# Two-layer hybrid model: block transposes on VectorE in the triangular doubling of the delta-rule layer

### What is the reference?

```python
def gated_deltanet(h, w_in, conv_w, a_log, dt_bias, o_gain, w_out):
...
    kk = jnp.einsum('bhnid,bhnjd->bhnij', kc, kc)
    A = jnp.where(strict, kk * dec * bc[..., :, None], 0.0)
    lhs = A + jnp.eye(C, dtype=jnp.float32)
    rhs = jnp.concatenate([kc * (bc * jnp.exp(gc))[..., None], vc * bc[..., None]], axis=-1)
    sol = lax.linalg.triangular_solve(lhs, rhs, left_side=True, lower=True, unit_diagonal=True)
...
```

### What does the change do?

Behind levels 1 and 2 (`n` = 8 to 23) VectorE now writes `d_in` from `d_tr` with one transpose instruction per head, which turns each 32x32 block in its place. TensorE's turns and ScalarE's copies are left out for these 16. They stay for the first form of the inverse (`n` below 8) and behind level 3 (`n` = 24 to 31). `x_of` of levels 2 and 3 waits for a new semaphore, `blocks_turned`, and the counts of the old one are renumbered.

```diff
--- before.py
+++ after.py
@@ -358,9 +358,9 @@
         o_raw = kn_all
         dn = {n: sem("dn_" + n) for n in (
             "tap", "conv", "sq", "ssq", "root", "inv", "gate", "bq", "bk", "row", "diff", "kn", "qn", "vt", "vt_out",
-            "kk", "qq", "kt", "kt_out", "dec", "erow", "at", "qk", "qd", "raw", "negexp", "fixed", "two", "rows", "bg", "bgt",
+            "kk", "kt", "kt_out", "dec", "erow", "at", "qk", "qd", "raw", "negexp", "fixed", "rows", "bg", "bgt",
             "pair", "clear", "x", "x_out", "dd", "d", "t", "d_in", "ks", "r", "u", "u_out", "o", "o_out", "s_up", "s_new",
-            "osq", "osum", "row_used", "oroot", "ohi", "olo", "oinv", "onorm", "ospread", "zero", "pads", "bgt_out", "eg", "ot", "block", "low", "v_last", "rows8", "unit", "from")}
+            "osq", "osum", "row_used", "oroot", "ohi", "olo", "oinv", "onorm", "ospread", "zero", "blocks_turned", "bgt_out", "eg", "ot", "block", "low", "v_last", "rows8", "unit", "from")}
         block = ctx.enter_context(nc.Block())
         def chunk(name, u, q):
             return u * PER[name] + (FIRST[name] + q)
@@ -1457,6 +1457,9 @@
         SPLIT_AT = (3, 6)
         LOW_SPLITS = (8, 12, 16, 20, 24, 30)
         ROW_PLACE = ((6, 256), (6, 128), (6, 0), (4, 0), (2, 0), (1, 0), (0, 0))
+
+        def turn_no(n):
+            return n if n < DNH else n - 2 * DNH
 
         def sub_row(k):
             b, at = ROW_PLACE[k - 1]
@@ -1627,7 +1630,10 @@
                 if n < 2 * DNH:
                     pe.wait_ge(dn["d"], n - DNH + 1)
                 else:
-                    pe.wait_ge(dn["d_in"], n - DNH + 1)
+                    if n < 4 * DNH:
+                        pe.wait_ge(dn["blocks_turned"], n - 2 * DNH + 1)
+                    else:
+                        pe.wait_ge(dn["d_in"], turn_no(n - DNH) + 1)
                 wait(pe, dn["x_out"], n - DNH - 1)
                 part = part_of(n)
                 for c in range(NC):
@@ -1660,7 +1666,7 @@
 
             def turn(n):
                 pe.wait_ge(dn["d"], n + 1)
-                wait(pe, dn["d_in"], n - 1)
+                wait(pe, dn["d_in"], turn_no(n) - 1)
                 if n == 1:
                     pe.wait_ge(dn["gate"], 2)
                 for c in range(NC):
@@ -1678,7 +1684,7 @@
                     if i < LEVELS * DNH:
                         x_of(i)
                 if n == LEVELS * DNH:
-                    pe.wait_ge(dn["d_in"], (LEVELS - 1) * DNH)
+                    pe.wait_ge(dn["d_in"], 2 * DNH)
                     keep_clock(6, 4)
                 for i in two:
                     if DNH <= i - 2 < LEVELS * DNH:
@@ -1687,7 +1693,7 @@
                     if TURN_FIRST + i - DNH < DNH:
                         turn(TURN_FIRST + i - DNH)
                 for i in two:
-                    if DNH <= i - 4 < (LEVELS - 1) * DNH:
+                    if 3 * DNH <= i - 4 < 4 * DNH:
                         turn(i - 4)
                 for i in two:
                     if turn_at(i) is not None:
@@ -1933,11 +1939,12 @@
                     split_after(act, split_hi, "w_dn_gate", split_of[n], 0)
                 if n == 3:
                     last_value()
-                act.wait_ge(dn["t"], n + 1)
-                src, dst = by_chunk(bank[4 + n % 2][0:C, 0:TP]), by_chunk((d_in if n >= DNH else d_tr)[:, n % DNH, :])
-                if n >= DNH:
-                    src, dst = lower(src, n // DNH), lower(dst, n // DNH)
-                nc.scalar.activation(dst, src, ACT.Copy).then_inc(dn["d_in"], 1)
+                if n < DNH or n >= 3 * DNH:
+                    act.wait_ge(dn["t"], turn_no(n) + 1)
+                    src, dst = by_chunk(bank[4 + n % 2][0:C, 0:TP]), by_chunk((d_in if n >= DNH else d_tr)[:, n % DNH, :])
+                    if n >= DNH:
+                        src, dst = lower(src, n // DNH), lower(dst, n // DNH)
+                    nc.scalar.activation(dst, src, ACT.Copy).then_inc(dn["d_in"], 1)
                 if turn_at(n + 3) is not None:
                     value_copy(turn_at(n + 3))
             gate_silu(DNH - 1)
@@ -2122,6 +2129,10 @@
                     else:
                         nc.vector.tensor_tensor(upper(by_chunk(d_tr[:, k % DNH, :]), lv), upper(by_chunk(d_tr[:, k % DNH, :]), lv),
                                                 upper(by_chunk(bank[2 + k % 2][0:C, 0:TP]), lv), ALU.subtract).then_inc(dn["d"], 1)
+            def turned_blocks(k):
+                if DNH <= k < 3 * DNH:
+                    dve.wait_ge(dn["d"], k + 1)
+                    nc.vector.transpose(d_in[:, k % DNH, :], d_tr[:, k % DNH, :]).then_inc(dn["blocks_turned"], 1)
             for n in range(DNH, LEVELS * DNH + 2, 2):
                 masked(n)
                 masked(n + 1)
@@ -2130,6 +2141,8 @@
                         expand(TURN_FIRST + 1 + i - DNH)
                 subtracted(n)
                 subtracted(n + 1)
+                turned_blocks(n - 2)
+                turned_blocks(n - 1)
                 if n in LOW_SPLITS:
                     split_after(dve, split_lo, "w_dn_gate", LOW_SPLITS.index(n), 0)
             for c in range(NC):
```

### What does the profiler show before the change?

The page is one execution under the profiler, slowest core; times in us unless marked ns, Lnnn a source line. Parts: engine busy times, 40 slices in busy tenths (PEclk is TensorE's granted clock), DMA queues, the critical chain, the costliest instruction groups (busy, mean ns, idle before and its releaser), DMA issues.

```text
span 1167.4 us, 25209 instructions
## 1 busy us (share of the span) xinstructions
PE 1121.7 (96%) x9418; PEld 1028.7 (88%) x9418; DVE 807.6 (69%) x1557; ACT 708.4 (61%) x1455; POOL 70.4 (6%) x80
## 2 busy tenths in 40 slices
PE   5999999999999989999899999999999999999997
PEld 5888888899999979989898899999877999789985
DVE  4888894777775457887545567887466666857676
ACT  6777765565654447975435466666345778546653
POOL 0000000011210000002000001111000000000000
PEclk9999999899999989999999999999999999999999
DMA  7433334155556525450211426655654545444431
GB/s 254 146 108 108 123 111 129 60 173 177 173 149 181 153 81 181 147 170 19 70 54 36 135 69 208 221 183 192 210 168 138 185 136 204 139 159 139 133 127 54
DMA packets 48432, 163.59 MB, mean 140 GB/s; under 512 B 5376, under 2 KB 7808, under 8 KB 47840
## 3 DMA queue, kind: packets, MB, share of 16 engines
q1 hardware_dynamic: 48352, 162.49, 43.6%
HBM read 161.42 MB, written 1.05 MB: 139 GB/s over the span
## 4 chain that ended last, share of the span: by engine, by line
PE 82%; DVE 9%; ACT 5%; issue 2%; DMA 1%; SPq 0%; DVEq 0%; ACTq 0%
PE banks L407 19%; PE banks L408 18%; PE banks L409 18%; PE banks L2264 4%; PE banks L2265 4%; PE banks L2266 4%; DVE w_lo L390 2%; PE banks L883 2%; ACT w_hi L385 2%; PE banks L861 1%; PE banks L846 1%; PE banks L550 1%; PE banks L843 1%; DVE m L583 1%; PE banks L1669 1%
## 5 line engine op out<-in xcount | busy, mean ns | idle before, releaser
L390 DVE TENSOR_TENSOR w_lo<-raw,w_hi 128x1024 fp32r<-128x1024 f32 (+5 forms) x318 | 368.8, 1163 | 151.6 <-ACT w_hi L385 149.6
L407 PE MATMUL banks<-x_hi,w_hi 128*128 128x272 f32 (+2 forms) x1496 | 441.2, 295 | 5.7 <-DVE x_lo L563 1.9
L408 PE MATMUL banks<-x_lo,w_hi 128*128 128x272 f32 (+2 forms) x1496 | 429.6, 287 | 0.2 <-issue 0.2
L409 PE MATMUL banks<-x_hi,w_lo 128*128 128x272 f32 (+2 forms) x1496 | 428.0, 286 | 0.0
L385 ACT ACTIVATE w_hi<-raw 128x1024 fp32r<-128x1024 f32 (+5 forms) x318 | 310.3, 980 | 96.4 <-PE banks L409 59.4
L407 PEld LDWEIGHTS banks<-x_hi,w_hi 128*128 128x128 f32 x1496 | 283.0, 189 | 17.0 <-issue 7.7
L408 PEld LDWEIGHTS banks<-x_lo,w_hi 128*128 128x128 f32 x1496 | 283.4, 189 | 0.7 <-issue 0.5
L409 PEld LDWEIGHTS banks<-x_hi,w_lo 128*128 128x128 f32 x1496 | 283.3, 189 | 0.0
L1445 POOL TENSOR_TENSOR hid<-g_e,u_y 128x272 f32<-128x272 f32 (+1 forms) x44 | 49.4, 1124 | 529.6 <-ACT g_e L1389 529.6
L1415 DVE SCALAR_TENSOR_TENSOR g_y<-banks,par,g_y 128x271 f32<-128x271 f32 (+1 forms) x88 | 43.3, 492 | 44.6 <-ACT u_y L1382 39.0
L993 ACT ACTIVATE p_e<-s_m,mx 128x128 f32<-128x128 f32 (+3 forms) x112 | 47.7, 428 | 31.3 <-DVE mx L1136 24.7
(11 more groups left out here) (359 smaller groups left out, 1964.7 us busy)
## 6 DMA issues: line engine op xcount, KB each, us to landing
raw<-w_up SPq DMA_DIRECT2D x88, 512.0 KB, 4.7
raw<-w_attn SPq DMA_DIRECT2D x32, 512.0 KB, 4.4
raw<-w_dn SPq DMA_DIRECT2D x24, 512.0 KB, 3.7
raw<-w_moba SPq DMA_DIRECT2D x24, 512.0 KB, 3.6
raw<-w_down SPq DMA_DIRECT2D x22, 512.0 KB, 4.3
raw<-w_down SPq DMA_DIRECT2D x16, 384.0 KB, 3.2
raw<-w_mla SPq DMA_DIRECT2D x16, 384.0 KB, 3.2
raw<-w_down SPq DMA_DIRECT2D x16, 320.0 KB, 3.2
```

The costliest lines, as they stand in the source:

```text
L390: nc.vector.tensor_tensor(w_lo[:, at, 0:wd], raw[:, at, 0:wd], w_hi[:, at, 0:wd].bitcast(F32), ALU.subtract).then_inc(lo_done, 1)
L407: nc.tensor.matmul(dst, hi, src[0][:, k, c0:c1], start=first, stop=False)
L408: nc.tensor.matmul(dst, hi, src[1][:, k, c0:c1], start=False, stop=False)
L409: return nc.tensor.matmul(dst, lo, src[0][:, k, c0:c1], start=False, stop=last)
```

### What were the times without the change?

| | |
|---|---|
| time, median of 3 runs | 1170.0 us (1168.88 to 1172.2) |
| profiled execution: time, span | 1169.17 us, 1167.4 us |
| TensorE busy | 1121.7 us, 96% of the span |
| VectorE busy | 807.6 us, 69% |
| ScalarE busy | 708.4 us, 61% |
| chain that ended last | TensorE 82%, VectorE 9%, ScalarE 5% |
| granted TensorE clock | 0.99 |

### What did the forecast say?

The prediction took TensorE to bound the kernel where the change acts. Turns removed -5.0 us, late VectorE +0.5 and stalls +0.3 gave about -4.2 us, so 1165.8 us, between 1163.3 and 1169.5.

### What happened to the run time?

New time over old: 0.9966, so close to no change.

The changed kernel takes 1165.77 us (median of 21 runs, 1163.1 to 1170.65) where the kernel before takes 1169.94 us (21 runs, 1167.37 to 1175.28): ratio 0.9966, 95% interval 0.9956 to 0.9976, so 0.34% or about 4 us faster. Its profiled execution took 1165.63 us, its span is 1163.8 us against 1167.4 us.

The account below looks back on a forecast made before the run.

Parts of the forecast that it names:

- the three terms of the sum: Change in kernel time: -5.0 us for turns removed, +0.5 us for late VectorE, +0.3 us for TensorE's own stalls.
- The turns' price: TensorE, eight steps of the doubling: six turns per step stand in the chain for 0.63 us, 5.0 us removed in all.
- The two terms that were taken back: Eight steps of the doubling: 0.5 us lost where VectorE comes late, 0.3 us lost to growing TensorE stalls.
- steps in which VectorE comes late: Steps of the doubling with a weight split on VectorE: 0.5 us of the gain is lost there.
- longer stalls: TensorE in the doubling: its own stalls may grow as small products follow more densely, counted as 0.3 us lost.
- The unknown: VectorE's 96x288 transpose, for which no row stood: estimated at 0.35 to 0.45 us each from a product of 0.448 us.
- The sum put VectorE at 18.7 us: VectorE in the eight steps: 8 x 1.03 + 4 x 1.21 + 14 x 0.40 = 18.7 us, just under TensorE's 19.3 us.
- break-even at 0.8 us a transpose: VectorE in the eight steps: at 0.8 us for each transpose the change would neither gain nor lose.
- The strongest way to slower: VectorE: a transpose takes 1.0 us or more, so it needs 27.1 us, kernel about 1173 us; slower overall 0.08.

### Why was the prediction right, and which terms were mis-sized?

**The outcome.** The forecast was 1165.8 us, about 4.2 us less, and the change measured 1165.77 us, 4.2 us less by the medians (ratio 0.9966, 0.9956 to 0.9976). The main cause is the one named: TensorE, which sets the end of every step of the doubling, no longer does 48 turns. The same kernel with only those turns put back, into banks that nobody reads, took 1171.99 us, ratio 1.001 (0.9996 to 1.0025) to the kernel before; the whole gain went with them. The path was right; the three terms of the sum were each off, and their errors cancelled.

**The turns' price was too high.** The forecast took 0.63 us for the six turns of a step, 5.0 us for the eight steps of `n` = 12 to 27 (two heads each), from the row of the chain. The chain gives overlapping time to one of two neighbours. Before the change a step had 0.63 us of turns and 0.33 us for the three value turns behind them, after it 0.46 us for the value turns alone: 0.63 + 0.33 - 0.46 = 0.50 us is what it gets back. The starts say nearly the same: the turns of one step before began at 582.28 us and the next instruction at 582.81 us, 0.53 us later. Three of the eight steps have no value turns; there a gate tile follows, 0.15 us in the chain before and 0.33 us after, and 0.63 + 0.15 - 0.33 = 0.45 us comes back. In all that is 3.9 us, not 5.0.

**What a stall costs is more than its row.** These are instructions of TensorE in the kernel before, from the timeline of 565 to 584.2 us, first undisturbed and then with a stall:

```profile
571.10 0.57 PE L1641 MATMUL banks<-d_in,a_tr 32*32 32x32 f32 x36
571.50 0.62 PE L1658 MATMUL banks<-d_tr,x_st 32*32 32x32 f32 x36
...
573.78 0.50 PE L1641 MATMUL banks<-d_in,a_tr 32*32 32x32 f32 x29
575.06 0.28 PE L1641 MATMUL banks<-d_in,a_tr 32*32 32x32 f32 x7 [0.77 <-issue]
575.18 0.57 PE L1658 MATMUL banks<-d_tr,x_st 32*32 32x32 f32 x36
```

The products of `update` (L1658) start 0.40 us behind those of `x_of` (L1641) undisturbed, and 1.40 us with the stall: the row says 0.77 us and the step loses 1.00 us. By the same measure the stalls of 0.24 and 0.73 us cost 0.52 and 0.92 us, together 2.44 us, and the one stall of 1.59 us in the changed kernel costs 1.86 us. With these costs off, the eight steps go from 21.90 to 18.62 us (us per step, start to start):

| `n` of the step | 12 | 14 | 16 | 18 | 20 | 22 | 24 | 26 |
|---|---|---|---|---|---|---|---|---|
| before | 2.30 | 2.98 | 2.69 | 2.68 | 3.00 | 2.59 | 2.79 | 2.87 |
| changed | 1.90 | 2.49 | 2.43 | 2.22 | 2.48 | 2.40 | 2.33 | 2.37 |

**The two terms that were taken back.** In five of the steps the difference is the 0.46 to 0.52 us of the turns. In the steps of `n` = 12, 16 and 22 it is 0.40, 0.26 and 0.19 us, so 0.6 us is given back where 0.5 us was forecast for steps in which VectorE comes late. With the transposes left out, 0.38 us of it returned: four undisturbed steps took 8.84 us instead of 9.22 us. The rest was there without transposes too, where the products of `update` took 0.51 and 0.52 us instead of 0.39 us; that they waited for VectorE fits, but no wait is listed. The other term, 0.3 us for longer stalls, missed in sign in the profiled pair: the stalls cost 2.44 us before and 1.86 us after, 0.6 us less. One profile of each kernel can't say whether the change did that, as these stalls also differ in length between kernels whose TensorE does the same work (0.73, 1.28 and 1.56 us at one instruction). So the steps give -3.9 + 0.6 - 0.6 = -3.9 us where the forecast had -5.0 + 0.5 + 0.3 = -4.2 us, and the two whole spans differ by 3.6 us. That the total fell on the median owes something to luck.

**ScalarE's copies were worth nothing, as said.** With the 16 copies left out and the turns kept the kernel took 1170.59 us, ratio 0.9996 (0.9983 to 1.001), and the eight steps less the rows of their stalls stayed at 22.60 us.

**VectorE stayed hidden, with more room than the sum gave it.** The unknown was the transpose, for which no row stood: 0.40 us was estimated from a 96x288 product of 448 ns. It measured 449 ns alone and 0.41 us of busy time each in the mean. By "VectorE: DVE Perf Modes" of the Trainium skill, section "The three transpose paths", VectorE turns 32x32 blocks only and writes them to SBUF; the change depends on that form, and the trace shows the SBUF tile written directly. "Vector Engine (DVE) Microarchitecture Reference" of the Trainium skill, section "The reshape front-end and per-opcode configuration", says that a transpose sustains one element per cycle per lane. The trace agrees in that a 96x288 transpose and a 96x288 product took 449 and 448 ns.

The sum put VectorE at 18.7 us for steps of 19.3 us and called that barely hidden, with a break-even at 0.8 us a transpose. Added busy times overstate what instructions cost that follow each other closely. In the kernel with every transpose doubled there are steps in which VectorE had no pause, and from start to start two masks and two subtractions took 0.86 us (1.03 us in the sum), four transposes 1.47 us, 0.37 us each, and a weight split 1.12 us (1.21 us in the sum). With these the changed kernel's VectorE needs 8 x 0.86 + 4 x 1.12 + 14 x 0.37 = 16.5 us, an estimate, for steps that take 18.6 us without their stalls. By this it can be late in single steps, but not in the sum. The doubled kernel took 1168.38 us, ratio 0.998 (0.9968 to 0.9991), where a break-even of 0.8 us would have it at the time of the kernel before; its median is 1.6 us above the changed one by the ratios, which is not clear of the noise. The strongest way to slower, a transpose of 1.0 us or more, was not near: 449 ns.

**What stays open.** What TensorE's stalls wait for no profile shows. Whether the gain depends on them from run to run is not settled either: with the transposes left out the kernel took 1168.26 us (ratio 0.9971, 0.9957 to 0.9985), no better than with them, and its profiled execution had two stalls and a lower clock in the same steps. The times leave the transposes a price of up to 2.2 us; the 0.4 us comes from four steps of one pair of traces.

### What carries over to other kernels?

Price a group on the chain by the distance from its start to the start of the next, and compare with a place where the next follows without it: the length in a row counts an overlap that the neighbour inherits. Price a stall in the same way, by how much later the next group starts than it does undisturbed: here a row of 0.77 us stood for 1.00 us. For an engine that receives work, use distances between starts too, step by step and not only in sum: here they said 2.33 us where lengths said 2.76 us. Here, moving a small transposition from the engine that ends every step to one that waited in most of them paid most of what the first engine had spent, and the copy that fell away on a third engine added nothing.

### What did the hardware show besides?

Stalls of TensorE in a dense stretch of small products are about as large as the effect studied. They stood at the same instruction in kernels with the same TensorE program, but with different lengths: in the step of `n` = 20 it was 0.73 us in the kernel before, 1.56 us in the changed kernel with the turns put back, and 1.28 us in the kernel with the turns and without ScalarE's copies. In the three kernels without the turns there was one in the step of `n` = 18, of 1.59 us in the changed kernel, 1.32 us with the transposes left out and 2.14 us with the transposes doubled; with the transposes left out a second one of 1.37 us followed in the step of `n` = 24.

Some are followed by a stretch at a lower granted clock. After the stall of 2.14 us it was 0.57 from 576 to 580 us, near the 1.2 GHz of the two levels, and the 36 products of 32x32 that take 0.50 us took 0.79 us; after those of 1.32 and 1.37 us it was 0.73 in the same stretch and 0.63 from 584 to 588 us. After those of 1.28, 1.56 and 1.59 us it stayed at 1.00. "TensorE: Matmul & The Clock Gate" of the Trainium skill, section "Part 1: The HAM clock gate (the "warmup" mystery)", says that a clock gate lets fewer pulses through when TensorE has been less busy; the order of stall and lower clock agrees in two of these traces, and the others show that a stall of this size need not cost it.
